# Token mixer of a decoder trunk: V and U computed by pairs of output tiles with seven block products, kept in DRAM, spatial units set between units of the output projection

**Profiler page.** One profiled execution on the slowest core, in us unless ns is written; L12 is line 12 of the kernel. 1 busy time (PEld: TensorE's weight loads), 2 busy tenths in 40 slices (PEclk: granted clock), 3 DMA queues, 4 the chain that ended last, 5 costly groups with the idle time before them and its releaser, 6 DMA issues.

```text
span 2661.0 us, 36194 instructions
## 1 busy us (share of the span) xinstructions
PE 2573.8 (97%) x13680; PEld 2159.2 (81%) x13680; DVE 1438.4 (54%) x1742; ACT 956.9 (36%) x1513; POOL 149.4 (6%) x152
## 2 busy tenths in 40 slices
PE   6999999999999999999999998999999999999999
PEld 4999998778888878888899886666688888888887
DVE  5436434447877655555532552777348656544442
ACT  5436222113654531111211232677426544411110
POOL 0000000000000000000000001666100000000000
PEclk9999999999999999999999998899999999999999
DMA  6321422223244474342222244555313332632311
GB/s 276 105 104 48 159 88 90 83 80 143 92 168 140 161 281 170 133 159 87 103 82 85 91 152 131 118 130 123 126 33 131 127 122 99 228 145 90 110 48 71
DMA packets 104778, 326.67 MB, mean 123 GB/s; under 512 B 10336, under 2 KB 26720, under 8 KB 100704
## 3 DMA queue, kind: packets, MB, share of 16 engines
q1 hardware_dynamic: 104672, 325.18, 36.2%
HBM read 253.84 MB, written 71.30 MB: 122 GB/s over the span
## 4 chain that ended last, share of the span: by engine, by line
PE 87%; DVE 6%; ACT 3%; DMA 2%; issue 1%; POOL 1%; SPq 0%; ACTq 0%; DVEq 0%; POOLq 0%
PE PS L1845 21%; PE PS L1847 21%; PE PS L1846 21%; PE PS L1949 5%; PE PS L1951 5%; PE PS L1950 5%; DVE KEEP L1767 2%; PE PS L2247 2%; PE PS L2260 1%; PE PS L2228 1%; ACT PS L1138 1%; PE PS L2184 1%; PE PS L2229 1%; DMA MOD<-in_modw 1%; DVE X L1421 1%
## 5 line engine op out<-in xcount | busy, mean ns | idle before, releaser
L1421 DVE SCALAR_TENSOR_TENSOR X<-PS,MODV,X 128x1024 f32<-128x1024 f32 x148 | 190.0, 1284 | 440.1 <-PE PS L1847 426.8
L1845 PE MATMUL PS<-HID_HI,W_HI 128*128 128x512 f32 x1024 | 400.5, 391 | 8.5 <-DVE HID_LO L1549 5.0
L1846 PE MATMUL PS<-HID_LO,W_HI 128*128 128x512 f32 x1024 | 399.1, 390 | 0.0
L1847 PE MATMUL PS<-HID_HI,W_LO 128*128 128x512 f32 x1024 | 398.9, 390 | 0.0
L387 ACT ACTIVATE W_HI<-RAW 128x1024 fp32r<-128x1024 f32 x146 | 152.1, 1056 | 597.8 <-PE PS L1847 497.4
L1949 PE MATMUL PS<-W_HI,H_HI 128*128 128x256 f32 x1216 | 348.3, 286 | 5.7 <-DVE H_LO L1259 5.7
L1950 PE MATMUL PS<-W_HI,H_LO 128*128 128x256 f32 x1216 | 346.0, 285 | 0.0
L1951 PE MATMUL PS<-W_LO,H_HI 128*128 128x256 f32 x1216 | 346.0, 285 | 0.0
L1949 PEld LDWEIGHTS PS<-W_HI,H_HI 128*128 128x128 f32 x1216 | 235.4, 194 | 9.0 <-DVE H_LO L1259 8.0
L1950 PEld LDWEIGHTS PS<-W_HI,H_LO 128*128 128x128 f32 x1216 | 235.6, 194 | 0.3 <-issue 0.2
L1951 PEld LDWEIGHTS PS<-W_LO,H_HI 128*128 128x128 f32 x1216 | 235.4, 194 | 0.0
(11 more groups left out here) (200 smaller groups left out, 4465.9 us busy)
## 6 DMA issues: line engine op xcount, KB each, us to landing
RAW<-in_wt SPq DMA_DIRECT2D x208, 512.0 KB, 3.6
MODRAW<-in_modw SPq DMA_DIRECT2D x96, 512.0 KB, 3.6
HRAW<-hid_scratch SPq DMA_DIRECT2D x14, 2048.0 KB, 9.9
hid_scratch<-TN SPq DMA_DIRECT2D x60, 256.0 KB, 2.8
hid_scratch<-SCR SPq DMA_DIRECT2D x56, 256.0 KB, 3.9
x_scratch<-X SPq DMA_DIRECT2D x3, 4096.0 KB, 12.0
X<-x_scratch SPq DMA_DIRECT2D x6, 2048.0 KB, 10.2
QK<-qk_scratch SPq DMA_DIRECT2D x16, 768.0 KB, 6.3
```

Of the source, the lines that this page charges most:

```text
L1421: dve.scalar_tensor_tensor(X[:, k, :], flat(acc(u % 2)), MODV[:, gate + k:gate + k + 1], X[:, k, :], ALU.mult, ALU.add).then_inc(sem["acc_ ...
L1845: pe.matmul(dst, w_hi, m_hi, start=first, stop=False)
L1846: pe.matmul(dst, w_hi, m_lo, start=False, stop=False)
L1847: return pe.matmul(dst, w_lo, m_hi, start=False, stop=last)
```

**Starting point.**

| what | value |
|---|---|
| median of 3 runs | 2663.4 us (2663.28 to 2665.89) |
| the profiled execution | 2662.75 us, span 2661.0 us |
| TensorE matmuls | 2573.8 us busy (97%), 13680 instructions |
| VectorE | 1438.4 us busy (54%) |
| ScalarE | 956.9 us busy (36%) |
| chain that ended last | TensorE 87%, VectorE 6%, ScalarE 3%, DMA 2% |
| cut of a weight tile's low part (128x1024) on VectorE | 1219 ns |
| DMA | mean 123 GB/s, 326.67 MB |

**Task.**

```python
def _gmlp_mixer(h, w_in, v_norm_g, w_s, b_s, w_out):
    uv = jax.nn.gelu(h @ w_in, approximate=False)      # h (1,1024,1024), w_in (1024, 4096)
    u, v = jnp.split(uv, 2, axis=-1)
    v = _rmsnorm(v, v_norm_g)                          # over the 2048 channels of v
    v = v.reshape(B, n_chunks, CHUNK, GMLP_GROUPS, GMLP_WIDTH // GMLP_GROUPS)   # 8 chunks, 8 groups
    w_causal = jnp.tril(w_s)                           # (8, 128, 128)
    z = jnp.einsum("gts,bnsgc->bntgc", w_causal, v) + b_s.T[None, None, :, :, None]
    return (u * z.reshape(B, S, GMLP_WIDTH)) @ w_out   # w_out (2048, 1024)
...
    x = x + g1[:, None, :] * _gmlp_mixer(h, ...)
    h = _modulate(_rmsnorm(x, norm_g[layer, 1]), sh2, sc2)
    x = x + g2[:, None, :] * (jnp.square(jax.nn.relu(h @ mlp_w_up[layer])) @ mlp_w_down[layer])
```

**Modification.** V and U leave the token units. Their first four tiles of V are computed directly, the other 28 tiles of V and U by 14 pairs with seven products each, channels on partitions, by the scheme that the MLPs use; GELU follows and the results go to DRAM. The squares of V are added up over tiles on VectorE, and one sum over partitions gives the norm, which is spread over the partitions before the last two pairs end. A spatial unit takes two channel tiles of one group and half of the tokens: V comes back from DRAM, is scaled, turned by eight transposes, cut, multiplied by the spatial weights, given its bias, turned back by eight transposes, multiplied with U from DRAM, and cut. The first units stand between the products of the last pair, the others between the 32 units of the output projection. X is read again from the input meanwhile. Twenty-four rows of modulation weights are reduced in the mixer and the rest later. At the border to K and V, a column sum and a spread stand one and two units earlier, and the squares follow a unit later or earlier; after attention, the first output tile's half starts ahead of the last two weighings. The diff, cut to TensorE's part, the steps of a spatial unit on VectorE, and the border after attention:

```diff
...
+VPAIRS = 6
+VHALF = [0, 1, 1, 0]
+SPUNITS = 16
+GMODS = 24
...
             pe.wait_ge(sem["w_lo"], 4)
-            for k in range(KT):
-                pe.wait_ge(sem["h_lo"], FIRST_PIECES.index((0, k)) + 1)
+
+            def first_half_units():
+                for k in range(KT):
+                    pe.wait_ge(sem["h_lo"], FIRST_PIECES.index((0, k)) + 1)
+                    for t in range(4):
+                        mm = three(PS[:, t, :], W_HI[:, k, t * P:(t + 1) * P], W_LO[:, k, t * P:(t + 1) * P],
+                                   H_HI[:, k, half_of(0)], H_LO[:, k, half_of(0)], k == 0, k == KT - 1)
+                        if k == KT - 1 and t % 2:
+                            mm.then_inc(sem["acc_full"], 1)
+                    if k in (0, 2, 4):
+                        mod_cols(k // 2 + 1)
+                    if k in (1, 3):
+                        mod_rows(k // 2 + 2)
+
+            def second_half_units():
+                pe.wait_ge(sem["h_lo"], 16)
+                for a in range(2):
+                    pe.wait_ge(sem["acc_free"], freed(U_A + a))
+                    for t in range(2 * a, 2 * a + 2):
+                        for k in range(KT):
+                            mm = three(PS[:, t, :], W_HI[:, k, t * P:(t + 1) * P], W_LO[:, k, t * P:(t + 1) * P],
+                                       H_HI[:, k, half_of(1)], H_LO[:, k, half_of(1)], k == 0, k == KT - 1)
+                    mm.then_inc(sem["acc_full"], 1)
+
+            def turn_v(u):
+                pe.wait_ge(sem["v_scaled"], u + 1)
+                if u < 2:
+                    if u:
+                        pe.wait_ge(sem["uz_made"], u)
+                    else:
+                        pe.wait_ge(sem["v_kept"], 1)
+                elif u == 2:
+                    pe.wait_ge(sem["c_made"], PRODUCTS * PAIRS)
+                else:
+                    pe.wait_ge(sem["uz_made"], u)
+                b = 6 if u < 2 else 4
                 for chunk in range(4):
-                    sl, dst = slice(chunk * CHUNK, (chunk + 1) * CHUNK), PS[:, chunk, :]
-                    hi, lo = W_HI[:, k, :], W_LO[:, k, :]
-                    pe.matmul(dst, H_HI[:, k, sl], hi, start=(k == 0), stop=False)
-                    pe.matmul(dst, H_LO[:, k, sl], hi, start=False, stop=False)
-                    mm = pe.matmul(dst, H_HI[:, k, sl], lo, start=False, stop=(k == KT - 1))
-                    if k == KT - 1:
-                        mm.then_inc(sem["acc_full"], 1)
-                if k in (0, 2, 4):
-                    mod_cols(k // 2 + 1)
-                if k in (1, 3):
-                    mod_rows(k // 2 + 2)
-
-            for u, (pair, chunk) in enumerate(SECOND):
-                pe.wait_ge(sem["v_gelu"], (3, 5)[u] if u < 2 else u + 5)
-                if u == 0:
-                    pe.wait_ge(sem["h_lo"], 16)
-                token_unit(Count(T_V + 2 * pair), chunk, u % 2)
-            with pe.Fori(0, 2) as i:
-                for j in range(2):
-                    n = Count(T_V + 4 + 2 * j, 4, i)
-                    pe.wait_ge(sem["w_lo"], (n + 2).v)
-                    for chunk in range(NCHUNK):
-                        u = Count(12 + 8 * j + chunk, 16, i)
-                        pe.wait_ge(sem["v_gelu"], (u + 1).v)
-                        token_unit(n, chunk, u % 2)
...
+                    for f in range(2):
+                        c = (chunk % 2 * 2 + f) * P
+                        mm = pe.transpose(PS[:, b + chunk // 2, c:c + P], v_unit(u)[:, f, chunk * P:(chunk + 1) * P],
+                                          IDENT[:])
+                mm.then_inc(sem["vt_full"], 1)
+
+            def spatial(u):
+                g = group_of(u)
+                pe.wait_ge(sem["vt_lo"], u + 1)
+                if u:
+                    pe.wait_ge(sem["z_kept"], u)
                 else:
                     pe.wait_ge(sem["ws_lo"], 1)
+                for chunk in range(4):
+                    c = chunk % 2 * 2 * P
+                    sl = slice(c, c + 2 * P)
+                    mm = three(PS[:, 6 + chunk // 2, sl], ws(WS_HI, g), ws(WS_LO, g), VT_HI[:, chunk // 2, sl],
+                               VT_LO[:, chunk // 2, sl], True, True)
                 mm.then_inc(sem["sp_full"], 1)
 
+            def turn_z(u):
+                pe.wait_ge(sem["z_kept"], u + 1)
+                b = 6 if u < 2 else 4
+                for f in range(2):
+                    for chunk in range(4):
+                        c = (chunk % 2 * 2 + f) * P
+                        mm = pe.transpose(PS[:, b + f, chunk * P:(chunk + 1) * P], Z[:, chunk // 2, c:c + P], IDENT[:])
+                mm.then_inc(sem["zt_full"], 1)
+
+            def gate(v, between=None):
+                q, i = divmod(v, KT)
+                half, j = divmod(i, 4)
+                n, a, sl, r = Count(T_G + 4 * q + j), v % 2, half_of(half), j
+                if half == 0:
+                    pe.wait_ge(sem["w_lo"], tiles_cut(n).v)
+                if v == 0:
+                    pe.wait_ge(sem["c_made"], PRODUCTS * (PAIRS - 1) + 2)
+                if v == 1:
+                    pe.wait_ge(sem["c_made"], PRODUCTS * PAIRS)
+                pe.wait_ge(sem["acc_free"], freed(U_G + v - 2))
+                turns = [(m, k) for ks in ((0, 1), (2, 3)) for m in range(2) for k in ks] if j == 0 else [
+                    (m, k) for m in range(2) for k in range(4)]
+                for x, (m, k) in enumerate(turns):
+                    if j == 0 and m == 0 and k in (0, 2):
+                        pe.wait_ge(sem["uz_lo"], 4 * q + 2 * half + k // 2 + 1)
+                    mm = three(PS[:, 2 * a + m, :], W_HI[:, 2 * k + m, r * P:(r + 1) * P],
+                               W_LO[:, 2 * k + m, r * P:(r + 1) * P], UZ_HI[q % 2][:, k, sl], UZ_LO[q % 2][:, k, sl],
+                               k == 0, k == 3)
+                    if x == 7:
+                        mm.then_inc(sem["acc_full"], 1)
+                    if x == 3 and between is not None:
+                        between()
+
+            def gates():
+                for v in range(4 * KT):
+                    u = v // 2 + 2
+                    if u < SPUNITS and v % 2 == 0:
+                        spatial(u)
+                        gate(v, lambda: turn_z(u))
+                        if u + 1 < SPUNITS:
+                            turn_v(u + 1)
+                    else:
+                        gate(v, (lambda: spread(1, 0)) if v == 4 * KT - 3 else None)
+                    if v == 4 * KT - 4:
+                        column_sums(1, 0)
+
...
 
+            def mixer(pair):
+                with pe.Fori(0, PAIRS // 2 - 2) as i:
+                    for x in range(2):
+                        pair(Count(2 + x, 2, i), x, False)
+
+                def statistic(n):
+                    if n == 2:
+                        pe.wait_ge(sem["v_diag"], 2)
+                        for half in range(2):
+                            mm = pe.matmul(fours(PS[:, 6 + half, :]), ONES[:], SQS[half], start=True, stop=True)
+                        mm.then_inc(sem["v_spread"], 1)
+
+                def first_units(n):
+                    if n in (2, 5):
+                        turn_v(n // 5)
+                    if n in (3, 6):
+                        spatial(n // 6)
+                    if n == 4:
+                        turn_z(0)
+
+                pe.wait_ge(sem["v_added"], 6 + 4 * VPAIRS)
+                pe.wait_ge(sem["mod_red"], GMODS)
+                for half in range(2):
+                    for c in range(4):
+                        mm = pe.matmul(V_COLS[:, 4 * half + c:4 * half + c + 1], V_TOT[:, half, c * P:(c + 1) * P],
+                                       ONES[:, 0:1], start=True, stop=True)
+                mm.then_inc(sem["v_col"], 1)
+                pair(Count(PAIRS - 2), 0, False, statistic)
+                pair(Count(PAIRS - 1), 1, False, first_units)
+                turn_v(2)
+                turn_z(1)
+                gates()
...
+            def v_scale(u):
+                dve.wait_ge(sem[f"gv_in{u % 4}"], u // 4 * 16 + 16)
+                half = u % 4 // 2
+                rs = V_TOT[:, half, :] if u < 2 else RS_V[:, half, :]
+                if u < 2:
+                    dve.wait_ge(sem["v_kept"], 1)
+                else:
+                    dve.wait_ge(sem["v_moved"], 1)
+                for f in range(2):
+                    c = 2 * group_of(u) + f
+                    v = dve.scalar_tensor_tensor(v_unit(u)[:, f, :], v_unit(u)[:, f, :], VGC[:, c:c + 1], rs,
+                                                 ALU.mult, ALU.mult)
+                v.then_inc(sem["v_scaled"], 1)
+
+            def v_lo(u):
+                dve.wait_ge(sem["vt_hi"], u + 1)
+                dve.tensor_tensor(VT_LO, turned(u), VT_HI.bitcast(F32), ALU.subtract).then_inc(sem["vt_lo"], 1)
+
+            def uz_mul(u):
+                dve.wait_ge(sem["zt_full"], u + 1)
```

(140 more changed lines are left out.)

907 lines of the change are left out of this document (471 added, 436 removed).

**Effect.** The edit saved 1.1% of the run time.

The kernel after took 2633.5 us (median of 4, 2630.3 to 2636.0), the kernel before in the same series 2663.3 us: a ratio of 0.9886, 95% interval 0.9869 to 0.9903, so 29.9 us less. The forecast was 2619 us, 2604 to 2641.

The account below looks back on a forecast made before the run. TensorE was taken to bound the mixer: -58 us for V and U, +17 for transposes, +2 for the statistic, -5 at the borders, so -44 us, about 2619 us, range 2604 to 2641 us.

Parts of the forecast that it names:

- V and U need 58 us less of TensorE, the spatial units' transposes 17 us more, the statistic 2 us more: 39 us less: Mixer on TensorE: V and U from 367 to 309 us, 256 transposes instead of 128, plus the sum of squares over partitions.
- The waits at the old borders and the new ones are even: Mixer: old border waits (5.7, 2.5, most of 8.7 us) partly vanish, offset by waits for h's sums and spatial handovers.
- VectorE fits, since its added work is 2 to 3 us in a pair of 19 us: Mixer's pairs: VectorE, busy 56.42 of 80 us in the MLP's pairs, still fits with square sums and modulation rows added.
- The statistic costs its own matmuls: V's norm in the mixer: the sum of squares over partitions adds about 2 us, by estimate; no waits priced separately.
- The clock: Mixer matmuls priced at full granted clock: 0.120 us for 256 columns, 0.226 us for 512.
- The product saved carries the gain: Mixer's fourteen pairs: theory that computing the last product twice adds 29 to 38 us, giving about 2666 us.
- The borders give 5 us: Later borders: first output tile after attention saves most of 3.7 us, the border to K and V about 1 us.
- The total, 2619 us with a range to 2641: Whole kernel: about 44 us less, 2619 us, range 2604 to 2641; chance 0.92 of faster by over 0.2%.
- The spatial units hide behind two units of the projection, or else 2683 us: Output projection: otherwise 16 spatial units each idle TensorE some 4 us, 64 us in all; slower by over 0.2%: chance 0.05.

**Why the direction was right and the size was not.**

The main cause: the change made the kernel 29.9 us faster, and only about half of that comes from the mixer. By the two profiled executions, 27.0 us apart, 13.4 us were gained by the end of the mixer, 3.0 us in the first MLP and 10.6 us at the two later borders; the edits at these borders, put alone into the kernel before, took 15.0 us off (2662.4 to 2647.4 us). The mixer's part, some 14 us, is what was left of 39 us of TensorE work saved there, after about 25 us more of waits and half clock than before. With the root of V's statistic taken first and 17 modulation rows reduced without being loaded, the kernel took 2613.4 us, so 20.1 us of that loss lie in two places.

- *V and U need 58 us less of TensorE, the spatial units' transposes 17 us more, the statistic 2 us more: 39 us less.* Right in the sum. By the distances between matmuls in the traces (0.1202 us for 256 columns, 0.2267 us for 512) V and U went from 367 to 310 us. A period of two output units and a spatial unit lasts 14.16 us; less 48 wide and 12 narrow matmuls, 16 transposes take 1.84 us, 0.115 us each, so 128 more cost 15 us. The statistic's own matmuls take 4 us at full clock. Sum: 39 us.
- *The waits at the old borders and the new ones are even.* This step failed. It began with a misread row: the 5.7 us of waits for the low part of h, taken as the old mixer's, lie all nine at the border to K and V (1321 to 1358 us), where the forecast then put only 1 us; and of the 8.7 us for X, 3.4 us lie in the first MLP. From the end of the start's modulation sums (53.6 us before, 54.7 us after) to the first MLP, time less work at full clock was 21 us before (590.4 - 569.0) and 46 us after (575.9 - 529.7). Of the 46, 16 lie in the pairs (274.5 us for 1140 matmuls, 258.4 us of work), 29 between the last pair of the first twelve and the output projection (79.7 us for 51 us of work), and 1 in the output projection.
- *VectorE fits, since its added work is 2 to 3 us in a pair of 19 us.* This read busy time only, and failed with it. VectorE works in order, and the single buffer for modulation rows, into which the next row is loaded only after the last was reduced, makes it wait for a transfer in the middle of the sums that release TensorE's banks: 13.5 us in U's pairs. With 17 rows not loaded and all reductions kept, the kernel took 2621.6 us, 11.9 us less. What a second buffer would give was not run. The Trainium skill ("TensorE: Matmul & The Clock Gate", in "Architectural detail") says that ScalarE and VectorE take their queues strictly in order; the trace agrees, VectorE standing 2.3 us for a row at 330 us with two block sums behind it.
- *The statistic costs its own matmuls.* It also puts two dependences in TensorE's way. Its column sums use a bank in which the row for the reductions lies, so they wait 4.6 us for the last modulation row; the spread waits 5.6 us, because root and reciprocal stood behind six block cuts in the queues. Taking root and reciprocal first gave 2624.9 us, 8.6 us less; leaving the statistic out gave 2615.1 us, 18.4 us less.
- *The clock.* The forecast had all matmuls at full clock. From the end of the twelfth pair to the output projection TensorE waits six times, 20 us in all, and at four of these waits (4.6, 5.6, 3.1 and 3.6 us; not at 1.8 and 1.3 us) the granted clock falls to the lower level: wide matmuls 0.427 us apart instead of 0.227, the first spatial product 0.213 us apart instead of 0.12. The clock in that stage was 0.87 on average. Of the 29 us that it lasted beyond its work, 9 us are not idle time, so by estimate each of the four cost its length and some 2 us more. The Trainium skill ("TensorE: Matmul & The Clock Gate", in "Wait — 56ns, not 53.3ns?") gives 426.7 ns for 512 columns at 1.2 GHz, and the trace agrees.
- *The product saved carries the gain.* Only in part. With the last product of each pair computed twice, 38.1 us of matmuls, the kernel took 2652.1 us, 18.6 us more. About half of what the seven products save went into waits that longer pairs cover.
- *The borders give 5 us.* Too small, by a factor of three with the border edits alone (15.0 us) and of two by the traces of the kernel after (10.6 us). The waits removed there are 3.7 and 2.4 us long, but at the border to K and V the old waits had let the granted clock fall to 0.59 for 10 us, and the new order of sums, spread and pieces keeps it at 1.00: with the border edits alone 8.3 us there and 6.6 us behind attention. In the kernel after the first border gave only 5.1 us, and the trace says why: the copy of X, moved between the stores of V, holds one of them up, VectorE waits 8.3 us for it and TensorE 3.6 us, with a clock of 0.83 in the 10 us behind. No run took this copy away.
- *The total, 2619 us with a range to 2641.* The time fell within the range by luck. The borders gave 5.6 us more than forecast and the first MLP 3.0 us that the sum did not have, where a wait of 3.4 us for X is gone; why it went was not tested. Without both the gain would be 18.4 us by the traces, by estimate about 2645 us, outside the range.
- *The spatial units hide behind two units of the projection, or else 2683 us.* They hide: 222 of 222 us busy in that stage. Only the first ones, between the products of the last pair, do not; 5.1 to 6.7 us of waits for the low part of a turned V, part of them with low clock behind, stay in all kernels that were run and were not tested by themselves.

What stays open: how the rest of the losses divides, some 26 us of waits and half clock in the mixer, of which about 6 us come at the start, where TensorE waits 2.2 and 1.2 us for the second half of h and for the first GELU.

**What to carry to other kernels.**

When TensorE gets less to do in a stage, what other engines did in its shadow comes out: list for the new, shorter stage each queue in order, with its waits for transfers, and not only its busy share. A statistic that closes a loop belongs at the head of the queues that finish it. Its column sums had better not use a bank that something late still holds; the last row cost a wait of 4.6 us here, though a bank of their own was not tried. And price a wait on TensorE by its length plus the matmuls at half clock behind it, in both directions: a border cleaned of small waits gives back more than the waits' sum, and a large copy put among small stores can bring in a wait of its own.

**What was not expected of the hardware.**

A stretch of small waits costs more than one can read from the list of waits. At the border to K and V the kernel before had 5.7 us in nine waits, the longest 1.5 us. Six of them, 3.7 us together, lie between 1349 and 1358 us, and the window 1354 to 1364 us has 41 matmuls instead of 85 at a granted clock of 0.59. With the border edits alone these six are gone, the clock stayed at 1.00 up to K, and the border was 8.3 us shorter.

The list does not tell the clock by itself. The other three waits (1.0, 0.7 and 0.3 us) stand at the start of the border in both kernels, with a lower clock before and full clock with the border edits alone:

```profile
1318.00:1328.00 10.00, 8.01 (x47) 7.24 (x46) 8.13 (x12) 7.13 (x8) 0.29 (x3) 0.83 0.87 367
```
```profile
1322.00:1332.00 10.00, 8.02 (x61) 7.32 (x59) 9.41 (x13) 6.86 (x8) 0.29 (x3) 1.00 0.33 89
```

The first line is the kernel before, the second the one with the border edits. So of the 8.3 us some 1.7 us (0.17 of 10 us), by estimate, are due to the clock at these three waits, which the edits did not touch.
